# RWKV-7 recurrence on one core: a 2x2-block solve's first product is issued ahead of the second group-norm product, with a projection quarter between them

### What is the reference?

```python
def rwkv_layer(x, ...):                       # T = 256 prompt rows + 8 sample rows
    h = rmsnorm(x, g_pre)
    p_shift, q_mem, gate = split(h @ w_in)    # r, k, v and two low-rank parts; D = 2048
    s = p_shift + (prev - p_shift) * mu       # token shift
    r, k, v, wl, al = split(s)
    w = -softplus(-(w0 + tanh(wl) @ w_w2)) - 0.5
    decay, a = exp(-exp(w)), sigmoid(a0 + al @ w_a2)
    kk = k * k_k / |k * k_k|                  # per head of 64
    k_mod = k * (1 + (a - 1) * k_a)
    for t in rows:                            # per head, S is 64 x 64
        S = S * w_t + (S @ -kk_t) kk_t a_t + v_t k_t
        y_t = S @ r_t
    mean, var = moments of y over each head
    yn = (y - mean) * rsqrt(var + GN_EPS) * ln_w + ln_b      # the group norm
    out = (yn + bonus, o_mem) * silu(gate) @ w_o
    return x + rmsnorm(out, g_post)
```

### What does the change do?

Within a turn, TensorE's call `group_norm(1)` moves behind `level_w(0)` and `project_part(2)`. No other engine's order is changed, and no work is added or left out.

```diff
                 project_part(1)
                 key_squares()
                 bonus_sums()
-                group_norm(1)
                 level_w(0)
                 project_part(2)
+                group_norm(1)
                 level_d(0)
                 project_part(3)
                 turn(0)
```

### What does the profiler show before the change?

The page is one execution under the profiler, slowest core; times in us unless marked ns, Lnnn a source line. Parts: engine busy times, 40 slices in busy tenths (PEclk is TensorE's granted clock), DMA queues, the critical chain, the costliest instruction groups (busy, mean ns, idle before and its releaser), DMA issues.

```text
span 1755.8 us, 27649 instructions
## 1 busy us (share of the span) xinstructions
PE 1626.5 (93%) x9506; PEld 1289.1 (73%) x9506; DVE 1063.7 (61%) x5004; ACT 387.1 (22%) x966; POOL 161.4 (9%) x295
## 2 busy tenths in 40 slices
PE   8999988998999899889989999999999999999995
PEld 6867756766777667567977777777777777778895
DVE  4467568555565555527872467777777777331755
ACT  2011012111121212221121433333333333221011
POOL 1001222211222212220000000000000000020000
PEclk9999999998999999999999999999999999999998
DMA  9449999999999999997433223333332323374341
GB/s 385 172 158 374 410 420 396 413 420 407 386 391 421 419 414 406 405 379 284 144 148 135 101 98 106 100 100 100 100 100 100 100 77 115 107 263 175 143 146 50
DMA packets 101725, 419.94 MB, mean 239 GB/s; under 512 B 41797, under 2 KB 46289, under 8 KB 91985
## 3 DMA queue, kind: packets, MB, share of 16 engines
q0 software_dynamic: 41680, 218.91, 31.0%
q1 hardware_dynamic: 53256, 187.54, 28.4%
q10 hardware_dynamic: 6648, 11.73, 1.7%
HBM read 405.28 MB, written 12.85 MB: 238 GB/s over the span
## 4 chain that ended last, share of the span: by engine, by line
PE 69%; DMA 11%; DVE 11%; ACT 5%; issue 3%; POOLq 1%; SPq 0%; POOL 0%; ACTq 0%; DVEq 0%
PE psum L696 17%; PE psum L764 10%; PE psum L1095 9%; DMA kvr<-in_cv 9%; PE psum L746 6%; PE psum L685 6%; PE psum L956 4%; PE psum L734 2%; PE psum L1142 2%; DVE kvr L1840 1%; DMA kvr<-in_ck 1%; PE psum L1152 1%; PE psum L707 1%; PE psum L722 1%; ACT gT L1688 1%
## 5 line engine op out<-in xcount | busy, mean ns | idle before, releaser
L1840 DVE CUSTOM_DVE_ANT_0 kvr<-kvr,arena 128x128 f32<-128x128 f32 x1440 | 313.9, 286 | 167.5 <-DMA kvr<-in_ck 167.5
L696 PE MATMUL psum<-hT,wring 128*128 128x264 f32 x1408 | 333.9, 393 | 0.0
L696 PEld LDWEIGHTS psum<-hT,wring 128*128 128x128 f32 x1408 | 266.6, 193 | 61.4 <-issue 17.9
L1095 PE MATMUL psum<-hT,kvr 128*128 128x264 f32 x1152 | 282.7, 390 | 1.8 <-DVE hT L2188 1.8
L1095 PEld LDWEIGHTS psum<-hT,kvr 128*128 128x128 f32 x1152 | 213.2, 191 | 42.4 <-issue 8.9
L956 PE MATMUL psum<-kvr,arena 128*32 128x384 f32 x1024 | 105.2, 521 | 21.7 <-DMA kvr<-in_cv 21.7
L746 PE MATMUL psum<-hT,kvr 128*128 128x264 f32 x512 | 121.8, 394 | 0.0
L1840 DVE DVE_READ_ACCUMULATOR2_ANT arena<- 128x1 f32 x1440 | 116.6, 81 | 0.0
L746 PEld LDWEIGHTS psum<-hT,kvr 128*128 128x128 f32 x512 | 97.6, 194 | 17.1 <-issue 0.4
L633 POOL DMA_DIRECT2D kvr<-in_cv x128 | 68.0, 531 | 325.1 <-PE psum L956 236.1
L633 POOL DMA_DIRECT2D kvr<-in_ck x128 | 67.9, 530 | 291.2 <-issue 177.9
(11 more groups left out here) (417 smaller groups left out, 2330.2 us busy)
## 6 DMA issues: line engine op xcount, KB each, us to landing
kvr<-in_ck POOLq DMA_DIRECT2D x128, 768.0 KB, 13.3
kvr<-in_cv POOLq DMA_DIRECT2D x128, 768.0 KB, 12.9
kvr<-in_wrkv SPq DMA_DIRECT2D x12, 3072.0 KB, 13.1
kvr<-in_wo SPq DMA_DIRECT2D x14, 2048.0 KB, 8.2
wring<-in_wkv SPq DMA_DIRECT2D x12, 2048.0 KB, 11.7
wring<-in_wm SPq DMA_DIRECT2D x8, 2048.0 KB, 11.8
wring<-in_wg SPq DMA_DIRECT2D x8, 2048.0 KB, 12.1
kvr<-in_wg SPq DMA_DIRECT2D x8, 2048.0 KB, 8.7
```

The costliest lines, as they stand in the source:

```text
L696: last = mm(psum[:, m % 2, 0:n], w[:, k, t * P:(t + 1) * P], rhs[:, k, 0:n], start=(k == 0), stop=(k == KT - 1))
L1095: last = mm(psum[:, m % 2, 0:T], w[:, k, t * P:(t + 1) * P], hT[:, k, :], start=(k == 0), stop=(k == KT - 1))
L1840: last = v_.tensor_tensor_reduce(page, page, qb[:, n % 2, h * P:(h + 1) * P], 1.0, 0.0, ALU.mult, ALU.add, S[:, n % 2, j * FH + h:j * FH + ...
```

### How long did it take before?

| What | Value |
| --- | --- |
| median time (lowest to highest) | 1762.13 us (1756.99 to 1763.01) |
| profiled execution: its time / its span | 1757.49 us / 1755.8 us |
| mean granted clock of TensorE | 0.977 of full speed |
| PE matmul busy | 1626.5 us, 93% of the span |
| PE weight load (PEld) busy | 1289.1 us, 73% |
| DVE (VectorE) busy | 1063.7 us, 61% |
| ACT (ScalarE) busy | 387.1 us, 22% |
| HBM traffic over the span | 238 GB/s |

### What did the forecast say?

The prediction took VectorE, not TensorE, to set the pace up to turn(0). A delay of 1.15 us in each of turns 1 to 9 summed to 10.4 us, giving 1772.5 us, range 1767.0 to 1777.5.

### Did it help?

Run time went up by 0.54%.

The changed kernel takes 1770.81 us (median; 1766.58 to 1771.86) against 1760.97 us (1756.99 to 1763.01) of the kernel before, timed beside it: 9.84 us more, a ratio of 1.0054 with a 95% interval of 1.0029 to 1.0079.

A forecast was written before the change was run, and what follows sets the result against it.

The forecast's parts named there:

- VectorE sets the pace here, not TensorE: Turn's start to the inputs of turn(0): VectorE runs almost without a gap and TensorE waits for it, 0.55 us at turn(0).
- The norm's product is issued 1.9 us later and holds `variances()` up by 1.15 us: group_norm(1) issued near 1211.6 instead of 1209.72; variances() starts 1.15 us later, on the path to turn(0).
- TensorE gives back ahead of `level_d(0)` what it gained: Ahead of level_d(0): ScalarE's square root and copy shift, so TensorE stands some 1.9 us, where it stood not at all.
- Nothing later in the turn absorbs it: Rest of the turn: moves by about 1.15 us, since the later waits hang on shifted events.
- Turns 10 and 11 cost about nil: Turns 10 and 11: only level_w(0) stands between, without a projection quarter, so the delay is about nil.
- The sum: Turns 1 to 9, each with a norm and a quarter: 9 x 1.15 = 10.4 us slower in all.
- The way to the other side: TensorE's order limits, VectorE catches up before turn(0): up to 0.86 us saved per turn, 7.7 us, 1754.4 us; faster 0.04.

### Why was the prediction right?

The main cause: with `level_w(0)` and a projection quarter ahead of it, the norm's second product (TensorE's `group_norm(1)`) now comes out about 1 us after VectorE needs it. VectorE waits 0.94 us at `variances()`, its reading of that product, in the turn shown, and 8.4 us in turns 1 to 9. The rest of the next pair's preparation stands behind that wait, up to the inputs of `turn(0)`, TensorE's transposes of the prepared keys, for which TensorE waits in any case. In the traces `turn(0)` starts 9.17 us after `diagonals()` (VectorE's input for `level_w(0)`) before and 10.20 us after it with the change, 1.03 us later. With the same order on TensorE, but the norm's variances and square root taken behind the preparation, the kernel took 1756.34 us, 0.17% less than the kernel before, and VectorE's rows show no wait from `diagonals()` to the inputs of `turn(0)`: what the new order on TensorE costs, it costs through that reader.

- **VectorE sets the pace here, not TensorE.** Right, and shown from both sides. Putting the projection quarter alone ahead of the norm filled TensorE's wait for the norm's input with 1.75 us of work, and the time stayed (ratio 1.0003, 0.9991 to 1.0016): TensorE stood 1.38 us ahead of `level_d(0)`, the next product, instead. The forecast has VectorE alone as the path behind `variances()`, and that is not the whole of it: ScalarE's square root, copy, table load and exponentials run beside VectorE's work behind `variances()` and end a little after it. VectorE waited about 0.26 us for them in both kernels, so the later `variances()` delayed both ways at once.
- **The norm's product is issued 1.9 us later and holds `variances()` up by 1.15 us.** Right; the difference is slack, the time by which the product used to be ready before VectorE came to it. Counted from `diagonals()`, the forecast has the product issued at about 3.96 us and `variances()` at 4.81 us; measured are 3.83 us and 4.70 us, against 2.08 us and 3.67 us before. The delay was 1.03 us where 1.15 us was forecast; the term was 0.12 us too large in each turn, as `level_w(0)` and the quarter, strung in the new order, took 0.89 and 1.67 us of weight loads where 1.00 and 1.74 us had been read. With `level_w(0)` alone ahead of the norm, the product was in time and the kernel took 1761.51 us (ratio 1.0009): a slack there was. Its size is an estimate from the two traces: `variances()` at 1211.31 in the kernel before, less the product's issue there at 1209.72, less the 0.87 us from its issue to its reader with the change (1217.59 to 1218.46), is 0.72 us.
- **TensorE gives back ahead of `level_d(0)` what it gained.** Right in size, 1.95 us against a forecast of 1.9 us, but this wait is not the cost. With ScalarE's copy taken ahead of its square root that wait went away, and the wait ahead of `turn(0)` grew from 0.59 to 2.17 us. `turn(0)` itself came only 0.22 us sooner, and the kernel was no faster (1773.36 us; some 6 us of it, by an estimate from the turns' lengths, go with a lower clock in four of the turns).
- **Nothing later in the turn absorbs it.** Right: over turns 0 to 10 the distance from the first to the last `diagonals()` grew from 468.7 to 477.9 us, 9.2 us, of which 9.1 us fall in turns 1 to 9.
- **Turns 10 and 11 cost about nil.** Right for turn 10, which is 41.79 us long before and 41.78 us after by the starts of `diagonals()`. Wrong for turn 11, by 0.78 us: no pair is left to prepare there, so VectorE comes to `variances()` at once and already waited 2.29 us for the product; it now waits 3.18 us, and that lies on the path: `level(0)` of VectorE, which reads `level_d(0)`'s result, starts 0.78 us later. How much of it reaches the end of the turn is not seen against this execution of the kernel before, in which the granted clock was 0.50 from 1524 to 1527 us. Against the run with the quarter alone ahead of the norm, whose turn 11 has the old order, it is still 0.78 us where VectorE copies the turn's outputs (32.42 us after `diagonals()` against 31.64 us).
- **The sum.** Forecast 9 x 1.15 = 10.4 us; measured in the traces 9.2 + 0.78 = 10.0 us, and in the medians 9.84 us. The too large delay (9 x 0.12 = 1.1 us) and the overlooked turn (0.78 us) nearly cancel, which is luck. The time itself was forecast as 1772.5 us from a kernel before of 1762.13 us; beside the changed kernel that one took 1760.97 us. Whether the loss is above or below half a per cent these times do not decide: the ratio is 1.0054, its interval 1.0029 to 1.0079.
- **The way to the other side**, that TensorE's order is the limit and 0.86 us of saved wait per turn counts, did not come about: in none of the three orders of TensorE that shortened its wait ahead of the norm did the time fall while VectorE's and ScalarE's orders stood (1761.51, 1760.61 and 1770.81 us).

What a strict order on an engine does can be read in the wait itself: for the 0.94 us at `variances()` VectorE starts nothing, though the input of `normal_keys()`, the next step of the preparation, is ready (with `variances()` moved away, `normal_keys()` followed VectorE's previous instruction without a gap, 3.68 us after `diagonals()`, where with the change `variances()` began at 4.70 us). The Trainium skill says on its page "PSUM — Partial Sum Buffer", section "Engine vs sequencer instructions", that the queues of ScalarE and VectorE are strictly first in, first out; this wait of VectorE agrees.

### What carries over to other kernels?

Before work is moved ahead of a product on TensorE, look for when the reader of that product comes to it, not for when its input is ready: the difference is the slack, here some 0.72 us behind a wait of 1.64 us of the weight loads. One piece of work, of 1.0 or 1.75 us, fitted into wait and slack; both together cost 1.03 us a turn. Here a wait that was filled on the engine that did not set the pace came back further down, under another name (1.64 us ahead of the norm's product became 1.38 us ahead of the next one, at the same time); the row that shows whether anything was won is the next one at which the pacing engine is waited for. If the order is wanted all the same, take the late reader out of the pacing engine's way: here that brought 1770.81 us to 1756.34 us.

### What was not expected of the hardware?

With the change and ScalarE's copy ahead of its square root, TensorE's weight loads stood for 2.17 us ahead of `turn(0)`. In one such turn the granted clock was 1.00 up to that wait, 0.87 and then 0.54 in the stretches behind it, and 1.00 again in the stretch from 5.3 us after `turn(0)` began; from `turn(0)` to `level_d(1)`, TensorE took 5.44 us (1227.67 to 1233.11) where it took 3.86 us in the same part of a turn of the kernel before (1216.81 to 1220.67). The turn was 1.35 us longer than with the change alone. Four of the nine turns were longer by as much, and in just these four the granted clock fell, to between 0.54 and 0.68, from some 3 us behind the start of `turn(0)`; in the other five it stayed at 1.00, though the wait ahead of `turn(0)` was the same (2.16 to 2.17 us of the weight loads in all nine). With the change alone a wait of 1.95 us, ahead of `level_d(0)`, left the clock at 1.00. So a wait that moved to another place cost more here than the wait itself; why the clock fell in these turns and not in the others stays open. The Trainium skill, page "TensorE: Matmul & The Clock Gate", section "What's actually happening", says that this clock has two levels, 1.2 and 2.4 GHz; the stretch at 0.54, close to half, between stretches at 1.00 agrees with it.
